# Keeping 64 instead of 87 weight blocks as bf16: convolution input and down-projection blocks are loaded as fp32 in every token block

## The chip, the cores and the metric

The kernel runs on all 8 cores of one Trainium2 chip, with no traffic between the cores: each core takes one prompt of 2048 tokens and four running streams of 64 tokens. The metric is the time of the slowest core on the device, in microseconds (us). The engines are TensorE (PE; its weight loads are PEld), VectorE (DVE), ScalarE (ACT), GpSimd (POOL) and SyncE (SP). POOL and SP also issue transfers (DMAs), which 16 DMA engines per core carry out.

## What the reference computes

One layer over the residual stream x, cut to its parts:

```
proj = x @ w_in                              # 1024 -> 11264: q k v g | conv B, C, x | two gates
q, k = rotary(q), rotary(k) / 16
o, S = retention(q, k, v, S0, 64)            # 4 heads, state S per head, chunk by chunk
r    = (silu(g) * rms_norm_per_head(o)) @ w_ret_out
u    = cc * cx                               # convolution input, 1024 channels
conv = w0*u[t-2] + w1*u[t-1] + w2*u[t]
c    = (cb * conv) @ w_conv_out
m    = sigmoid(gr) * r + sigmoid(gc) * c
h    = layer_norm(alpha * x + m @ w_o)
a, b = split(h @ w_up)                       # 1024 -> 2 * 2816
y    = layer_norm(alpha * h + (silu(a) * b) @ w_down)
```

All inputs and outputs are fp32; the kernel's matmuls take bf16.

## The kernel before

Each core's 2304 tokens are cut into three token blocks s = 0, 1, 2 of 768 tokens (six tiles of 128). Every token block runs through all the weights. Within a token block the stages are: the four retention heads (query and key projection, value and gate projection, scores, output, state update), in which projections of the next head and then of the convolution fill TensorE between the small matmuls; the rest of the convolution input projection (steps "CV", with the blocks X, C, B for four pairs of channel groups, TensorE line 850); the gated merge (steps "M", lines 862 and 873); the output projection (line 884); the up projection (steps "UP", line 901); the down projection (steps "DN", line 910, with the 11 blocks D 0 to D 10). In the second half of the down projection the query and key projections of the next token block's head 0 (line 768) are woven in between its tiles.

**Weights.** They are packed in DRAM into 93 blocks of 128 x 2048 fp32 (tensor wb, 1.05 MB each). In SBUF there are 12 places of 128 x 2048 bf16 (0.52 MB each, sb_W). A planner walks through the fixed order of steps: as soon as the last matmul that reads a place has been made, the next block in the queue of all blocks is loaded into it. So a load is always about 11 blocks ahead of its use. The loads are issued by POOL (line 1285) in that order, and turn fp32 into bf16 on the way.

**Copies as bf16.** In token block 0, SP also writes the bf16 form of a block back to DRAM (tensor w16, line 1345) at the step that first uses it, for 87 of the 93 blocks. Token blocks 1 and 2 then load the block from w16 at half the bytes. `stored_for_later(key)` says for which blocks this holds: before, for all but head 0's projections K, Q, V, G, which are loaded as fp32 in every token block. Where a place in token block 0 held a block that is written back, the next load into it also waits until that write has landed (`w16_out`).

The keys are turned by DMA transposes in token blocks 1 and 2 (SP, line 1364, into sb_kd), read by ScalarE at line 957; in token block 0 TensorE turns them. Token block 0 has no DMA transposes.

Of the kernel before, what the change touches and what calls it, by code (L numbers as in the profile page):

```python
# [13 lines left out]
D = 1024  # L14
# [164 lines left out]

def stored_for_later(key):  # L180

    return not (key[0] in ("K", "Q", "V", "G") and key[1] == 0)


def steps():
# [131 lines left out]
class Plan:  # L317


    def __init__(self, order, blocks):  # L320
# [19 lines left out]
        emptied = [None] * NWB  # L340
        holds = [None] * NWB
        fresh = {(0, key) for key in blocks if stored_for_later(key)}

        def load(step, most=NWB):
# [176 lines left out]
def build_program(cdec):  # L521
# [43 lines left out]
    with es:  # L565
# [703 lines left out]
        def pool_program(pool):  # L1269
            def load_weights(step):  # L1270
                for s, key in plan.loads.get(step, []):
                    if (s, key) == (0, ("K", 0)):
                        continue
                    place = plan.slot[s, key]
                    if plan.slot_before[s, key]:
                        g = plan.slot_before[s, key]
                        pool.wait_ge(*made(("V", 0, 0, g[2]) if g[0] == "V0" else g))
                        s0, key0 = plan.before_block[s, key]
                        if s0 == 0 and stored_for_later(key0):
                            pool.wait_ge(*w16_out[place].ev(key0))  # L1280
                    source = w_d
                    if s > 0 and stored_for_later(key):
                        pool.wait_ge(*w16_out[plan.slot[0, key]].ev(key))
                        source = w16_d
                    pool.do.dma_start(out=View(WR, place * 4096, 1, 2048, BF16)(0), in_=source[BLK[key]]).then_inc(*w_in[place].up((s, key)))  # L1285
# [195 lines left out]
```

## Time and profile before

| | |
|---|---|
| median of 3 runs | 1589.05 us |
| profiled execution | 1590.92 us |
| its span, core 7 (the slowest) | 1589.7 us |
| spans of the 8 cores | 1582.2 to 1589.7 us |
| TensorE busy | 1560.4 us, 98% of the span |
| granted TensorE clock | 0.997 to 0.999 of full speed |
| HBM read, written | 237.88 MB, 65.58 MB |

The profile is of one execution. Its time is 1.2 us above its span, and 1.9 us above the median of the runs. Matmuls overlap in their pipeline, so the mean duration of one is longer than the distance from one to the next; the pace of TensorE is read from the chain of work instead.

### The profile page before, as it was taken

What the parts mean: (1) busy time and instruction counts of PE and PEld (TensorE: products, weight loads), DVE (VectorE), ACT (ScalarE), POOL (GpSimd) and SP (SyncE); (2) the same over time, 40 slices, a digit from 0 to 9 for tenths busy, and PEclk for the clock granted to TensorE, in tenths of its full rate; (3) what the DMA queues carried; (4) which work ended last, traced back from release to release, by engine and by line L of the source; (5) the groups of instructions that cost most, each with busy time, mean ns of one, the idle gap of its engine ahead of it and who ended that gap; (6) DMA issues with size and microseconds to landing.
All of it is one profiled execution on the core that took longest, in us unless ns stands there. A gap on an engine that the chain in (4) does not pass through costs nothing.

```text
span 1589.7 us, 26954 instructions; the slowest of 8 cores (1582.2 to 1589.7 us)
## 1 busy us (share of the span) xinstructions
PE 1560.4 (98%) x9022; PEld 860.3 (54%) x9022; DVE 822.3 (52%) x1528; ACT 430.2 (27%) x857; POOL 258.1 (16%) x468
## 2 busy tenths in 40 slices
PE   5999999999999999999999999999999999999997
PEld 2555566655665444455665566544445566556654
DVE  2566673247322676668424732267666842473226
ACT  1555521112110045552111211004555221121100
POOL 2122211012010222221100211022222110121101
PEclk9999999999999999999999999999999999999999
DMA  9998899979999977457222643167756542235312
GB/s 187 204 216 187 193 224 210 209 155 186 214 217 220 235 253 175 137 135 239 78 99 93 180 165 107 54 129 254 186 150 149 180 136 94 94 119 160 106 41 80
DMA packets 113619, 256.18 MB, mean 161 GB/s; under 512 B 47696, under 2 KB 49360, under 8 KB 113488
## 3 DMA queue, kind: packets, MB, share of 16 engines
q0 software_dynamic: 40752, 149.70, 42.0%
q1 hardware_dynamic: 72160, 103.73, 21.1%
q8 instruction: 77, 1.26, 0.3%
q10 hardware_dynamic: 576, 1.05, 0.3%
q14 instruction: 54, 0.44, 0.1%
HBM read 237.88 MB, written 65.58 MB: 191 GB/s over the span
## 4 chain that ended last, share of the span: by engine, by line
PE 95%; DMA 3%; DVE 1%; issue 1%; POOL 0%; DVEq 0%; ACTq 0%; POOLq 0%; SPq 0%
PE P L901 22%; PE P L789 15%; PE P L850 12%; PE P L873 12%; PE P L910 9%; PE P L862 8%; PE P L768 7%; PE P L884 4%; PE P L841 2%; PE P L823 2%; DMA sb_W<-wb 1%; DMA sb_cst<-cs 1%; PE P L813 1%; PE P L778 1%; DMA sb_RA<-wb 1%
## 5 line engine op out<-in xcount | busy, mean ns | idle before, releaser
L901 PE MATMUL P<-sb_R,sb_W 128*128 128x384 bf16 x2112 | 345.7, 326 | 0.0
L901 PEld LDWEIGHTS P<-sb_R,sb_W 128*128 128x128 bf16 x2112 | 206.3, 98 | 136.0 <-issue 0.6
L789 PE MATMUL P<-sb_W,sb_xT 128*128 128x512 bf16 x1104 | 253.5, 379 | 0.0
L850 PE MATMUL P<-sb_xT,sb_W 128*128 128x384 bf16 x1152 | 195.7, 326 | 0.0
L789 PEld LDWEIGHTS P<-sb_W,sb_xT 128*128 128x128 bf16 x1104 | 106.9, 98 | 126.7 <-issue 2.8
L1285 POOL DMA_DIRECT2D sb_W<-w x174 | 95.7, 551 | 452.4 <-PE P L901 188.1
L768 PE MATMUL P<-sb_xT,sb_W 128*128 128x384 bf16 x768 | 143.7, 333 | 18.2 <-ACT sb_xT L937 9.7
L1190 DVE TENSOR_TENSOR sb_scr<-P,sb_scr 128x384 f32<-128x384 f32 x96 | 53.4, 557 | 196.1 <-PE P L862 164.7
L850 PEld LDWEIGHTS P<-sb_xT,sb_W 128*128 128x128 bf16 x1152 | 111.9, 98 | 77.9 <-issue 1.7
L1018 ACT ACTIVATE sb_scr<-P 128x384 f32<-128x384 f32 x132 | 64.7, 490 | 265.2 <-PE P L901 265.1
L873 PE MATMUL P<-sb_xT,sb_W 128*128 128x384 bf16 x768 | 133.1, 326 | 0.0
L862 PE MATMUL P<-sb_RA,sb_W 128*128 128x384 bf16 x768 | 132.7, 326 | 0.0
L1010 ACT ACTIVATE sb_scr<-P 128x384 f32<-128x384 f32 x96 | 46.7, 490 | 268.1 <-DVE sb_mT L1194 205.7
L768 PEld LDWEIGHTS P<-sb_xT,sb_W 128*128 128x128 bf16 x768 | 74.1, 99 | 76.8 <-issue 27.2
L1285 POOL DMA_DIRECT2D sb_W<-wb x104 | 57.2, 559 | 318.8 <-DMA w<-sb_W 98.5
L1133 DVE TENSOR_TENSOR sb_sTm<-P,sb_maskt 128x128 bf16<-128x128 f32 x72 | 20.9, 290 | 159.9 <-PE P L805 159.9
L862 PEld LDWEIGHTS P<-sb_RA,sb_W 128*128 128x128 bf16 x768 | 75.2, 98 | 50.3
L873 PEld LDWEIGHTS P<-sb_xT,sb_W 128*128 128x128 bf16 x768 | 75.1, 98 | 50.3
L942 ACT ACTIVATE sb_hset<-P 128x512 bf16<-128x512 f32 x72 | 42.8, 595 | 204.8 <-PE P L789 177.3
L993 ACT ACTIVATE sb_Sbf<-sb_St 128x512 bf16<-128x512 f32 x104 | 63.9, 630 | 79.2 <-DVE sb_St L1156 73.0
L1224 DVE TENSOR_TENSOR sb_mT<-P,sb_scr 128x384 bf16<-128x384 f32 x48 | 26.8, 557 | 98.0 <-PE P L901 98.0
L1156 DVE SCALAR_TENSOR_TENSOR sb_St<-sb_St,P 128x512 f32<-128x512 f32 x120 | 77.0, 683 | 0.3 <-issue 0.2
(103 smaller groups left out, 1750.6 us busy)
## 6 DMA issues: line engine op xcount, KB each, us to landing
sb_W<-w POOLq DMA_DIRECT2D x174, 512.0 KB, 5.1
sb_W<-wb POOLq DMA_DIRECT2D x104, 512.0 KB, 18.2
w<-sb_W SPq DMA_DIRECT2D x87, 512.0 KB, 13.9
sb_xres<-xp SPq DMA_DIRECT2D x16, 512.0 KB, 9.4
sb_xres<-sret SPq DMA_DIRECT2D x16, 512.0 KB, 5.7
ss_o<-sb_xres SPq DMA_DIRECT2D x16, 512.0 KB, 3.8
yp<-sb_RA SPq DMA_DIRECT2D x15, 512.0 KB, 4.7
sb_lnp<-lnp SPq DMA_DIRECT2D x12, 512.0 KB, 6.9
```

The costliest lines, as they stand in the source:

```text
L768: mm = pe.do.matmul(ps[:, 0:CW], wk(kc, hf * 128, hf * 128 + 128), xT[ci](kc), start=(kc == 0), stop=(kc == 7))
L789: mm = pe.do.matmul(ps[:, :], xT[chunk(t)](4 * kh + i, *xcols(t)), wk(i), start=(kh == 0 and i == 0), stop=(kh == 1 and i == 3))
L850: mm = pe.do.matmul(ps[:, 0:CW], wk(kc, c % 2 * 128, c % 2 * 128 + 128), xT[ci](kc), start=(kc == 0), stop=(kc == 7))
L862: mm = pe.do.matmul(ps[:, 0:CW], wk(i, c % 2 * 128, c % 2 * 128 + 128), goT[ci](8 * kh + i), start=(kh == 0 and i == 0), stop=(kh == 1 and ...
L873: mm = pe.do.matmul(ps[:, 0:CW], wk(kc, c % 2 * 128, c % 2 * 128 + 128), cvT(kc, ci * CW, ci * CW + CW) if name == "CO" else xT[ci](kc), s ...
L884: mm = pe.do.matmul(ps[:, :], mT(4 * kh + i, t * 128, t * 128 + 128), wk(i), start=(kh == 0 and i == 0), stop=(kh == 1 and i == 3))
L901: mm = pe.do.matmul(ps[:, 0:CW], wk(kc, j % 2 * 128, j % 2 * 128 + 128), hT(kc, ci * CW, ci * CW + CW), start=(kc == 0), stop=(kc == 7))
L910: mm = pe.do.matmul(ps[:, :], zT[j](0, t * 128, t * 128 + 128), wv(s, key, 4)(row), start=(i == 0), stop=(i == NJ - 1))
L993: act.do.activation(out=Sbf(a + hf), in_=St(2 * h + hf), func=AF.Copy).then_inc(*state_cast.up((s, h, t + 1)))
L1018: act.do.activation(out=into_scratch(st), in_=P[plan.bank[st]][:, 0:CW], func=AF.Silu).then_inc(free[plan.bank[st]], 1)
L1156: dve.do.scalar_tensor_tensor(out=St(a), in0=St(a), scalar=float(cdec[0, h]), in1=P[plan.bank[g]][:, :], op0=ALU.mult, op1=ALU.add).then_i ...
L1285: pool.do.dma_start(out=View(WR, place * 4096, 1, 2048, BF16)(0), in_=source[BLK[key]]).then_inc(*w_in[place].up((s, key)))
```

## The change

`stored_for_later` now also says no for the blocks X, C, B (12 blocks, convolution input) and D (11 blocks, down projection). Their 23 writes to w16 in token block 0 are gone, with the waits of later loads on these writes, and in token blocks 1 and 2 these blocks (46 loads in all) come from wb as fp32.

```diff
 def stored_for_later(key):
 
-    return not (key[0] in ("K", "Q", "V", "G") and key[1] == 0)
+    return not (key[0] in ("X", "C", "B", "D") or key[0] in ("K", "Q", "V", "G") and key[1] == 0)
```

The function is read at three places: by the planner (which blocks SP writes), by POOL's wait on the former content of a place, and by POOL's choice of source. In the order of instructions TensorE, VectorE and ScalarE have the same rows as before.

SP, the writes of weight blocks from the up projection to the end of the down projection of token block 0, with the first transposes and output rows behind them (w is w16):

```order
 L1345 DMA w<-sb_W 128x2048 x6
 L1338 DMA sb_lnp<-lnp 128x1024 x2
-L1345 DMA w<-sb_W 128x2048 x27
+L1345 DMA w<-sb_W 128x2048 x16
 L1364 DMA_TRANSPOSE sb_kd<-sb_hset 128x3x128 x2
 L1422 DMA yp<-sb_RA 128x1024 x3
```

The 11 writes of D blocks are gone from the end of that run; what follows on SP's queue is unchanged.

POOL, the loads from the up projection to the down projection of token block 1, between the two layer norms' root steps:

```order
 L1293 TENSOR_TENSOR sb_stat<-sb_stat,sb_ucar 128x1
-L1285 DMA sb_W<-w 128x2048 x23
-L1285 DMA sb_W<-wb 128x2048 x6
+L1285 DMA sb_W<-w 128x2048 x12
+L1285 DMA sb_W<-wb 128x2048 x17
 L1293 TENSOR_TENSOR sb_stat<-sb_stat,sb_ucar 128x1 x4
 L1285 DMA sb_W<-w 128x2048
```

The count and the places of the loads stay; 11 of them (D 0 to D 10) change their source from the bf16 copy to the fp32 original, and stand right ahead of the six fp32 loads for the next token block's head 0.

POOL, the first loads of convolution blocks in the heads of token block 1, before:

```order
L1285 DMA sb_W<-w 128x2048 x2
L1309 TENSOR_SCALAR sb_stat<-sb_stat,sb_vec 128x1
L1312 TENSOR_TENSOR sb_stat<-sb_stat,sb_ucar 128x1
L1285 DMA sb_W<-w 128x2048
L1309 TENSOR_SCALAR sb_stat<-sb_stat,sb_vec 128x1
L1312 TENSOR_TENSOR sb_stat<-sb_stat,sb_ucar 128x1
L1285 DMA sb_W<-w 128x2048 x2
```

and after:

```order
L1285 DMA sb_W<-w 128x2048
L1285 DMA sb_W<-wb 128x2048
L1309 TENSOR_SCALAR sb_stat<-sb_stat,sb_vec 128x1
L1312 TENSOR_TENSOR sb_stat<-sb_stat,sb_ucar 128x1
L1285 DMA sb_W<-wb 128x2048
L1309 TENSOR_SCALAR sb_stat<-sb_stat,sb_vec 128x1
L1312 TENSOR_TENSOR sb_stat<-sb_stat,sb_ucar 128x1
L1285 DMA sb_W<-wb 128x2048 x2
```

Nothing moved between the other POOL instructions (the ones on sb_stat belong to the RMS norm of the heads): X 0, C 0, then B 0 and X 1 stand where they stood, with another source.

## Rows read from the trace of the kernel before

**Rows 1.** The profile's first line.

```profile
span 1589.7 us, 26954 instructions; the slowest of 8 cores (1582.2 to 1589.7 us)
```

**Rows 2.** Waits of TensorE, core 7, 60 to 1580 us: total us, times, longest.

```profile
PE P L768 <- DMA sb_W<-wb: 1.6, 1, 1.6
```

**Rows 3.** The same view of core 6.

```profile
PE P L768 <- DMA sb_W<-wb: 2.7, 1, 2.7
```

**Rows 4.** Timeline of TensorE at that wait, core 7: start us, us, idle before.

```profile
532.11 1.46 PE L768 MATMUL P<-sb_xT,sb_W 128*128 128x384 bf16 x8 [1.63 <-DMA sb_W<-wb]
```

**Rows 5.** Chain that ended last, pieces of token blocks 0 and 1: start us, us.

```profile
387.19 102.70 PE P L901 x632
489.89 28.50 PE P L910 x132
518.99 12.88 DMA sb_W<-wb
...
905.31 102.70 PE P L901 x632
1008.01 33.24 PE P L910 x154
```

**Rows 6.** Issues on POOL, timeline, down projections of token blocks 0 and 1.

```profile
503.12 0.54 POOL L1285 DMA_DIRECT2D sb_W<-wb  x1 [4.09 <-DMA w<-sb_W]
518.99 1.07 POOL L1285 DMA_DIRECT2D sb_W<-wb  x2 [15.33 <-PE P L910]
...
1007.25 0.54 POOL L1285 DMA_DIRECT2D sb_W<-w  x1 [8.56 <-PE P L901]
1008.56 0.54 POOL L1285 DMA_DIRECT2D sb_W<-wb  x1 [0.78 <-PE P L901]
1037.05 2.65 POOL L1285 DMA_DIRECT2D sb_W<-wb  x5 [27.95 <-PE P L910]
```

**Rows 7.** First of the five loads issued from 1037.05 us on: us to landing.

```profile
DMA to landing us min/median/max: 7.1/7.1/7.1
```

**Rows 8.** DMA in 444 to 504 us: packets, MB, share; issues, median us to landing.

```profile
q0 software_dynamic: 1770, 6.46, 74.2%
q1 hardware_dynamic: 1770, 6.46, 28.5%
...
sb_W<-wb POOLq DMA_DIRECT2D x13, 512.0 KB, 19.4
w<-sb_W SPq DMA_DIRECT2D x13, 512.0 KB, 30.4
```

**Rows 9.** DMA in 960 to 1005 us.

```profile
q0 software_dynamic: 1184, 4.28, 29.9%
...
sb_W<-w POOLq DMA_DIRECT2D x8, 512.0 KB, 4.0
```

**Rows 10.** DMA in 1036 to 1058 us.

```profile
q0 software_dynamic: 720, 2.62, 74.1%
```

**Rows 11.** Stages: us, busy PE, PEld, DVE, ACT, POOL, granted clock, DMA share, GB/s.

```profile
640.00:720.00 80.00, 79.99 (x437) 40.40 (x436) 55.06 (x116) 43.44 (x88) 18.59 (x39) 1.00 0.51 143
960.00:1020.00 60.00, 60.00 (x353) 34.29 (x352) 13.35 (x23) 9.31 (x19) 5.37 (x10) 1.00 0.30 90
```

**Rows 12.** Timeline of POOL, the load of block B 3 in token block 1.

```profile
714.03 0.61 POOL L1285 DMA_DIRECT2D sb_W<-w  x1
```

**Rows 13.** Timeline of TensorE, first piece after the convolution input, token block 1.

```profile
765.91 2.28 PE L873 MATMUL P<-sb_xT,sb_W 128*128 128x384 bf16 x13
```

**Rows 14.** Timeline of SP, key transposes of head 3, token block 1.

```profile
660.76 2.43 SPq L1364 DMA_TRANSPOSE sb_kd<-sb_hset  x2
```

**Rows 15.** Timeline of ScalarE, the first read of what they turn.

```profile
683.56 0.50 ACT L957 ACTIVATE sb_kp<-sb_kd,sb_vec 128x256 bf16<-128x256 bf16 x1
```

**Rows 16.** Key transposes (line 1364) in 640 to 720 us.

```profile
DMA to landing us min/median/max: 2.3/5.1/6.0
```

**Rows 17.** Key transposes (line 1364) in 490 to 560 us.

```profile
DMA to landing us min/median/max: 2.4/11.1/20.2
```

## The prediction, made before the run

> **What bounds the kernel now.** I read the first line, then the waits of TensorE, then the chain, then the DMA queues stage by stage. The span is 1589.7 us [rows 1]. From 60 to 1580 us the slowest core's TensorE has one wait, 1.6 us long [rows 2], and it is a wait for a weight load; core 6 has the same one at 2.7 us [rows 3]. All else in that stretch is TensorE at its own pace, so two questions are left: does that wait go, and does any new one come. The pace itself doesn't depend on the weight traffic: the up projection takes 102.70 us for 632 matmuls in token block 0, with fp32 loads and writes beside it, and 102.70 us in token block 1, with bf16 loads alone [rows 5]. Also, the way from the start of one up projection to the next is 905.31 - 387.19 = 518.12 us. So the 16 DMA engines can be filled to the brim without slowing a matmul; only a load that lands late costs time.
>
> **What a load costs.** Engine time of one load is the queue's share times the window over the count. Block 0, up projection: 74.2% of 60 us over 13 fp32 loads = 3.4 us each; the 13 writes beside them take 28.5% of 60 over 13 = 1.3 us each [rows 8]. At the start of token block 2, 74.1% of 22 us over 5 fp32 loads = 3.3 us [rows 10]. Token block 1's bf16 loads: 29.9% of 45 us over 8 = 1.7 us [rows 9]. A converted load therefore asks for 1.7 us more of the engines. TensorE leaves far more room than that: a block is used by four groups of 8 matmuls at 102.70 / 632 = 0.1625 us, that is 5.2 us of TensorE for each load of 3.4 us.
>
> **Removed in token block 0: 23 writes.** 23 x 1.3 = 30 us of engine time go from the busiest part. TensorE waited for none of it, except at the one place. At the end of the down projection's first half five places come free together, and POOL issues the load of head 0's Q block at 518.99 us [rows 6]. It lands 12.88 us later, at 531.87 [rows 5], and TensorE, which wanted it at 532.11 - 1.63 = 530.48 us, waits [rows 4]. The wait is gone if the load lands within 530.48 - 518.99 = 11.5 us. The same load one token block later, issued at 1037.05 us [rows 6] with no writes around it, lands in 7.1 us [rows 7]. The 11 writes of D blocks, which SP issues during just this stage, are what the change takes away. The writes of the up projection's last blocks stay, and writes there take 30.4 us to land [rows 8], so some may still be under way at 519 us: about six of them and four loads are open at 504 us (30.4 and 19.4 us to landing, one issue each per 5.2 us), 6 x 1.3 + 4 x 3.4 = 22 us of work, done at about 526 us. That puts the load between 7.1 us and perhaps 10 us, under 11.5. The gain is 1.6 us on core 7, bounded by 0 and 1.6; I take 1.6, since the row at 1037 us is the nearest. Core 6 would gain 2.7, but it isn't the slowest. The waits of POOL on writes in front of its loads (4.09 us before the load at 503.12 [rows 6]) shorten too; they hold back nothing but loads that are early anyway: zero.
>
> **Added in token blocks 1 and 2: 46 loads from fp32.** The instructions are as many, on the same engine, in the same order, so issuing costs nothing new. What may cost is landing late. Two places:
>
> The D blocks. The shortest lead is that of the last, D 10, issued at 1007.25 us [rows 6] and first needed in the second half of the down projection, which starts a first half of 28.50 us [rows 5] after 1008.01, at 1036.5: 29.3 us ahead. Nine of the loads fall in 960 to 1020 us, where the DMA share is 0.30 [rows 11]; it becomes 0.30 + 9 x 1.7 / 60 = 0.55. In token block 0, at a share of 1.03 (74.2% + 28.5%), the same fp32 loads landed in 19.4 us [rows 8]. So even at that load D 10 has 10 us to spare. Behind D 10 stand K, one load at 1008.56, and nothing until 1037.05 [rows 6]; by then all D blocks have landed, so the Q block of token block 2 sees what it saw before. Cost: zero.
>
> X, C and B. Most of them are issued between 640 and 720 us in token block 1, at a share of 0.51 [rows 11]; eleven converted loads there make 0.51 + 11 x 1.7 / 80 = 0.74. The shortest lead is that of B 3, issued at 714.03 us [rows 12] and first used ten groups before the convolution input ends at 765.91 [rows 13], at 765.91 - 10 x 1.3 = 752.9: 38.9 us ahead, twice the 19.4 us. Cost: zero. Token block 2 repeats this.
>
> The change asks more of the memory. The 13 loads of 1.05 MB and 13 writes of 0.52 MB in the 60 us of [rows 8] make 20.4 MB, 341 GB/s for each core, with the engines at 1.03. The Trainium skill, "HBM Reference", section "Specifications (TRN2)", gives about 358 GB/s as a core's effective share; the trace agrees in so far as it stays 5% under it. By that figure alone an fp32 load would take at least 1.05 / 358 = 2.9 us (an estimate from that page) and the eleven D blocks 32 us, against 37 us by the row; both lie under the 57 us that TensorE spends on eleven blocks, and the sum would be the same.
>
> **The sum.** The profiled execution: 1590.92 - 1.6 + 0 = 1589.3 us. It stands 1.9 us above the median of the runs, so the median becomes 1589.05 - 1.6 = 1587.4 us.
>
> **Rivals.** (a) The wait stays, because the up projection's writes alone still hold the Q block back over 11.5 us. For it: they take 30.4 us to land. Against: 7.1 us in the quiet case, and half of the writes around 519 us are gone. Time: 1589 us.
>
> (b) Slower: the key transposes become late. In token blocks 1 and 2 SP has the keys turned by DMA on the same 16 engines. Head 3's transposes are issued until 660.76 + 2.43 = 663.2 us [rows 14], amid the converted loads, and ScalarE reads them at 683.56 us [rows 15]: 20.4 us of room, against at most 6.0 us to landing there [rows 16]. It decides from 20.4 us on, since ScalarE then stands still and TensorE runs out of free banks behind it. In the worst place of the trace, with the engines full, transposes took up to 20.2 us [rows 17], which just fits, and the stage will be at 0.74, not at 1. If they took twice this worst value, each of the two token blocks would lose 20 us: 1589 + 40 = 1629 us, 2.5% slower. Against it: the loads come one to three at a time. The Trainium skill, "DMA: Bandwidth & Descriptors", section "Queues, rings and completion order", says that each DMA engine takes turns between its queue rows, packet by packet; if so, a transpose doesn't stand behind whole loads, and the rows agree, in that it got through within 20.2 us while loads took about as long.
>
> (c) Slower, but little: fp32 loads by all eight cores run slower in these stages than they did in token block 0, say 9 us a block. Eleven D blocks then take 99 us against 57 us of TensorE plus 29 us of lead: 13 us late, in two token blocks 26 us: 1615 us, 1.6%. Nothing in the trace has a pace like that; block 0 holds 5.2 us with writes on top.
>
> (d) The change doesn't do what it says. The order of instructions has 23 writes less and the D, X, C, B loads with the other source, so this is out.
>
> A gain over 2% has no place to come from: beyond 60 us there are 1.6 us of waits in all, and what precedes 60 us is over before the first convolution block is used.
>
> **How the numbers follow.** Wait gone, nothing new: 0.73, 1587.4 us. (a) 0.20, 1589 us. (b) 0.02. (c), and smaller forms of (b) that cost 3 to 30 us, 0.05. The predicted time is 1587.4. Executions themselves scatter: two runs at 1588.34 and 1589.05, the profiled one at 1590.92, 2.6 us in all. From 1587.4 less this scatter to (a) plus it, the range is 1584.5 to 1591.8. About 2% is what a measurement of this kernel can tell from no change. Faster by over 2%: 0.01; within: 0.97; slower: 0.02, from (b).
>
> **What the changed profile would show.** TensorE's waits from 60 to 1580 us: empty, or under 1.6 us. The load at 519 us landing in 7 to 10 us. 46 more loads from wb, with no wait of TensorE on any; up projections still 102.70 us. DMA shares near 0.74 in 640 to 720 us and 0.55 in 960 to 1020 us. Key transposes to landing in 640 to 720 us below 15 us. HBM reads up by 46 x 0.52 = 24 MB, writes down by 12 MB. The prediction is wrong if a wait for sb_W or sb_kd turns up in token blocks 1 and 2, or if the matmuls' pace in the up projection differs between token blocks.

## The result, and the profile after

The changed kernel is 1% slower: its time is 1.0096 times that of the kernel before, 95% interval 1.0058 to 1.0134. It took 1601.5 to 1606.6 us in the three executions that count, where 1587.4 us was forecast and 1584.5 to 1591.8 us was the range. (Executions in which a whole die, cores 0 to 3 or 4 to 7, ran at a lower granted clock are left out of every time and ratio here and below, and where such a one was profiled, as for the blocks of heads 2 and 3, it is read on its other die.)

The first thing to look at is the spans of all the cores. The page's first line, and then the answer on the cores (span, mean granted clock):

```profile
span 1605.5 us, 26885 instructions; the slowest of 8 cores (1582.2 to 1605.5 us)
```

```profile
core 0: 1582.2 us, clock 0.998
core 1: 1584.5 us, clock 0.998
core 2: 1582.7 us, clock 0.998
core 3: 1585.9 us, clock 0.999
core 4: 1589.4 us, clock 0.997
core 5: 1605.5 us, clock 0.991
core 6: 1589.2 us, clock 0.997
core 7: 1582.2 us, clock 0.998
```

Five cores stand at 1582 to 1586 us, like those of the kernel before (1582.2 to 1589.7 us); core 5 is 23 us behind, and the slowest core is the time. In the two other executions it was core 2 instead, at 1602.9 and 1600.4 us. So the cost is an event that is rare on any one core and hits some core in each of the three, not a slower pace for all. (Cores 4 and 6 each hold a pause of TensorE in token block 2, 2.5 and 3.9 us, for which the profile names no cause.)

The waits of TensorE on core 5, from 60 to 1600 us, and those of ScalarE for the turned keys (total us, times, longest us):

```profile
PE P L813 <- ACT sb_hset L942: 14.6, 1, 14.6
PE P L820 <- ACT sb_Sbf L968: 1.9, 1, 1.9
```

```profile
ACT sb_kp L957 <- DMA sb_kd<-sb_hset: 20.4, 1, 20.4
```

[rows 2] had one wait there, 1.6 us, for a weight load. That wait is gone, as forecast, on all eight cores; the load behind it is now the first of five issued together, and the least landing time among the five is 5.1 to 7.0 us over the cores, 6.9 on core 5, against 12.88 in [rows 5]. In its place stands a wait for the key transposes of head 3 in token block 1. The timelines of SP and of ScalarE at that place, core 5, answer to [rows 14] and [rows 15]:

```profile
661.75 14.81 SPq L1364 DMA_TRANSPOSE sb_kd<-sb_hset  x2
```

```profile
700.13 0.51 ACT L957 ACTIVATE sb_kp<-sb_kd,sb_vec 128x256 bf16<-128x256 bf16 x1 [20.37 <-DMA sb_kd<-sb_hset]
```

Two transposes that SP issued in 2.43 us before now take 14.81 us to issue, and what ScalarE wanted at 700.13 - 20.37 = 679.76 us was there at 700.1. ScalarE works in order, so the value block's copy out of PSUM (line 942) waited behind the keys, and TensorE behind that copy.

The keys had little time left when their issue ended: 679.76 - (661.75 + 14.81) = 3.2 us, where the prediction had 20.4. Some 12.4 us of that went into the issue itself, and about 5 us into what stood ahead on SP's queue, the writes of two running states (line 1383, tensor ss_o). Their issue took 9.01 us, against 0.98 us on the same core before:

```profile
652.59 9.01 SPq L1383 DMA_DIRECT2D ss_o<-sb_xres  x2
```

The chain that ended last on core 5 leads through the same place (start us, us):

```profile
652.59 7.75 SPq L1383
661.75 10.61 SPq L1364
672.41 27.58 DMA sb_kd<-sb_hset
701.70 1.90 ACT sb_Sbf L968 x2
```

The landing of the transposes of line 1364 in 640 to 700 us, on core 5 and on core 0, counted from the start of their issue; [rows 16] had at most 6.0 us:

```profile
DMA to landing us min/median/max: 3.7/16.0/34.8
```

```profile
DMA to landing us min/median/max: 8.0/9.5/10.6
```

The last of the pair, on which the chain leads, took 27.58 us; the 34.8 us are those of the first, 10.61 us of them in its issue. Over the eight cores the longest landing in this stretch is 10.6, 14.1, 11.5, 28.1, 15.6, 34.8, 17.3 and 15.7 us, where no core of the kernel before has more than 6.1. So the transposes are slower on every core; only the miss is rare. Besides core 5 only core 3 waited for keys, 2.8 us in all.

Core 5 ends 23.3 us behind cores 0 and 7. Of these, 3.6 us are older than any load with another source: its first up projection starts at 385.07 us, that of core 0 at 381.50, and the distance was there at 38 us already. Between the first and the second up projection it loses 19.8 us to core 0, and after that nothing. The waits of TensorE make 14.6 + 1.9 = 16.5 us of the 19.8. The rest is in the stage's table (us, then busy PE, PEld, DVE, ACT, POOL, granted clock, DMA share, GB/s) and in TensorE's timeline behind the wait:

```profile
640.00:680.00 40.00, 39.99 (x214) 19.61 (x212) 26.69 (x54) 21.60 (x42) 9.09 (x18) 1.00 1.29 100
680.00:720.00 40.00, 23.53 (x115) 10.94 (x114) 12.99 (x29) 11.24 (x24) 3.56 (x8) 0.74 1.04 130
```

```profile
701.26 0.58 PE L813 MATMUL P<-sb_hset,sb_sTm 128*128 128x512 bf16 x1 [14.58 <-ACT sb_hset L942]
703.73 1.06 PE L820 MATMUL P<-sb_Sbf,sb_hset 128*64 128x512 bf16 x4 [1.89 <-ACT sb_Sbf L968]
704.73 2.74 PE L850 MATMUL P<-sb_xT,sb_W 128*128 128x384 bf16 x8
...
708.59 2.08 PE L850 MATMUL P<-sb_xT,sb_W 128*128 128x384 bf16 x8
...
712.23 1.46 PE L850 MATMUL P<-sb_xT,sb_W 128*128 128x384 bf16 x8
```

The granted clock, 1.00 in this stage of the kernel before, is 0.74 as a mean over 680 to 720 us. Behind the idle stretch of 14.6 us, eight matmuls take 2.74 us, close to twice the 1.46 us of a few us later: TensorE came back at the lower of its two levels (1.2 GHz; 0.50 granted in 700 to 705 us and 0.51 in 705 to 710) and then rose to 2.4 GHz again (1.00 in 710 to 715).

Now the DMA queues in 640 to 700 us: core 5 before, then core 5 and core 7 after (packets, MB written, share of 16 engines):

```profile
q1 hardware_dynamic: 7648, 3.67, 25.6%
q0 software_dynamic: 1152, 4.19, 22.9%
```

```profile
q1 hardware_dynamic: 5301, 2.19, 72.3%
q0 software_dynamic: 1060, 3.82, 56.2%
```

```profile
q0 software_dynamic: 1218, 4.42, 52.2%
q1 hardware_dynamic: 7503, 2.72, 41.4%
```

q0 holds POOL's weight loads, q1 what SP issues: transposes, states in and out. The change touches only q0's source here, and yet q1 became dear too. Its engine time per MB was 0.256 x 60 / 3.67 = 4.2 us; after, it is 0.414 x 60 / 2.72 = 9.1 us on core 7, which lost nothing, and 0.723 x 60 / 2.19 = 19.8 us on core 5. A part of this is another mix, as fewer of the large packets of the state writes fall in the window. Per packet it is 0.256 x 16 x 60 / 7648 = 32 ns before, and 53 and 131 ns after on cores 7 and 5.

Memory reads rose from 237.88 to 262.00 MB, writes fell from 65.58 to 53.52 MB, as forecast. The up projection's two pieces on core 5, token blocks 0 and 1, and the stage of the D blocks' loads there:

```profile
385.07 102.70 PE P L901 x632
...
921.15 102.70 PE P L901 x632
```

```profile
960.00:1020.00 60.00, 60.00 (x371) 36.14 (x370) 12.83 (x23) 11.29 (x23) 6.46 (x12) 1.00 0.56 105
```

### The profile page after: what moved, and what is told of

Read it like the earlier page. It is cut to its first block, busy times and chain, and to the rows that moved or that the text cites. A ratio compares the mean times of both kernels' runs of the same rounds, so it can differ in the third digit from the quotient of the medians.

```text
span 1605.5 us, 26885 instructions; the slowest of 8 cores (1582.2 to 1605.5 us)
## 1 busy us (share of the span) xinstructions
PE 1562.0 (97%) x9022; PEld 860.7 (54%) x9022; DVE 822.2 (51%) x1528; ACT 430.5 (27%) x857; POOL 257.2 (16%) x468
## 3 DMA queue, kind: packets, MB, share of 16 engines
HBM read 262.00 MB, written 53.52 MB: 197 GB/s over the span
## 4 chain that ended last, share of the span: by engine, by line
PE 92%; DMA 4%; SPq 1%; DVE 1%; issue 1%; POOL 0%; ACT 0%; DVEq 0%; ACTq 0%; POOLq 0%
PE P L901 21%; PE P L789 14%; PE P L850 12%; PE P L873 12%; PE P L910 9%; PE P L862 8%; PE P L768 7%; PE P L884 4%; PE P L841 2%; DMA sb_kd<-sb_hset 2%; PE P L823 1%; DMA sb_cst<-cs 1%; PE P L813 1%; SPq L1364 1%; DMA sb_W<-wb 1%
## 5 line engine op out<-in xcount | busy, mean ns | idle before, releaser
L1285 POOL DMA_DIRECT2D sb_W<-wb x150 | 83.0, 557 | 438.7 <-PE P L901 127.3
L1285 POOL DMA_DIRECT2D sb_W<-w x128 | 69.7, 547 | 323.6 <-PE P L873 135.4
L1293 POOL TENSOR_TENSOR sb_stat<-sb_stat,sb_ucar 128x1 f32<-128x1 f32 x36 | 38.6, 1073 | 240.3 <-DVE sb_stat L1110 240.3
## 6 DMA issues: line engine op xcount, KB each, us to landing
sb_W<-wb POOLq DMA_DIRECT2D x150, 512.0 KB, 12.4
```

## The experiments

All are told as a ratio to the kernel before, timed beside it. Each edits the line of `stored_for_later` unless said otherwise. The theories: A, fp32 loads that run beside the DMA transposes delay these; B, the added bytes cost wherever they are; C, the D blocks are at fault.

### Which blocks: four parts of the change

Only X, C, B:

```diff
-    return not (key[0] in ("K", "Q", "V", "G") and key[1] == 0)
+    return not (key[0] in ("X", "C", "B") or key[0] in ("K", "Q", "V", "G") and key[1] == 0)
```

> Only the 12 blocks X, C, B are left unstored and come as fp32; the 11 D blocks stay as before. Theory A (the cost comes from fp32 loads beside the DMA transposes of the keys in heads 2 and 3): slower than before by about as much as the whole change, ratio 1.007 to 1.012, one or two cores at 1595 us or more with a wait of ScalarE for sb_kd, the rest near 1583 us. Theory B (the cost comes from the added bytes as such, wherever they are): about half, 1.003 to 1.006. Theory C (the D blocks' fp32 loads are at fault, through the next token block's start): no difference to before, 0.998 to 1.002.

Measured: 1.0077 (1.0035 to 1.0120). Its ten runs show the event come and go: four took 1589.5 to 1590.1 us, the other six 1599.2 to 1611.6 us. The profiled one was among the four, and still ScalarE of core 5 waited 5.4 us for sb_kd in all; its landings there in 1157 to 1217 us (token block 2):

```profile
DMA to landing us min/median/max: 12.7/18.5/23.2
```

The ratio is where theory A had it, and C, which went up to 1.002, is out. B's 1.003 to 1.006 lies inside the interval, so the ratio alone doesn't rule B out; the run with 66 loads further down does.

Only D:

```diff
+    return not (key[0] == "D" or key[0] in ("K", "Q", "V", "G") and key[1] == 0)
```

> Only the 11 D blocks are left unstored; X, C, B stay as before. Theory A: no wait for sb_kd beyond 1 us; the 1.6 us wait for a weight load at the end of token block 0 is gone, every core at 1582 to 1588 us, ratio 0.997 to 1.000. Theory B: slower by 1.003 to 1.006. Theory C: slower by as much as the whole change, 1.007 to 1.012.

Measured: 0.9994 (0.9983 to 1.0005). No core waits for the weight load at the end of token block 0 any more and none for sb_kd; spans 1581.1 to 1587.4 us. The gain from the missing wait is real on each core and too small to be told in the time.

The first half of X, C, B, and the second half:

```diff
+    return not (key[0] in ("X", "C", "B") and key[1] < 2 or key[0] in ("K", "Q", "V", "G") and key[1] == 0)
```

> Only X, C, B of the first two pairs of channel groups (6 blocks) are left unstored; their loads are issued beside the key transposes of heads 2 and 3. Theory A: most of the cost is here, ratio 1.004 to 1.010, with a wait of ScalarE for sb_kd on some core. Theory B: a quarter of the cost, 1.001 to 1.004. If only the loads issued after the last key transposes matter: 0.998 to 1.002.

```diff
+    return not (key[0] in ("X", "C", "B") and key[1] >= 2 or key[0] in ("K", "Q", "V", "G") and key[1] == 0)
```

> Only X, C, B of the last two pairs of channel groups (6 blocks) are left unstored; their first loads are issued with or behind the last key transposes. Theory A: little, 0.999 to 1.003, waits for sb_kd under 2 us. Theory B: a quarter of the cost, 1.001 to 1.004, as for the first half.

Measured: 1.0031 (1.0005 to 1.0058) and 1.0004 (0.9994 to 1.0014). Four of the nine executions with the first half took 1595.1 to 1601.1 us, and none of the eight with the second over 1590.1. The first half came out a little below what A expected (1.004) and inside what B did (1.001 to 1.004), the second inside A and below B; the pair alone doesn't decide between them. Nor do the profiled executions, in which no core waits for sb_kd: the longest landing of the keys in 640 to 700 us is 15.2 us with the first half and 16.7 us with the second. The loads of the second half are issued from 671 us on, and so lengthen only head 3's later pair of transposes, which on core 5 of the kernel before has 696.21 - 671.64 = 24.6 us of room. The halves add up to 0.35%, the whole of X, C, B costs 0.77%, though the intervals are too wide to call that more than a sign that the cost rises faster than the number of loads. Of a wait that begins only beyond a room, that is to be expected.

### More fp32 loads, away from the transposes and beside them

```diff
+    return not (key[0] in ("UA", "UB", "D") or key[0] in ("K", "Q", "V", "G") and key[1] == 0)
```

> The 22 up-projection blocks and the 11 D blocks are left unstored, X, C, B stay as before: 66 more fp32 loads in token blocks 1 and 2, 20 more than in the change, but none while transposes are under way in the heads. Theory A (fp32 loads beside transposes are what costs): key transposes to landing as before, no wait for sb_kd, ratio 0.996 to 1.001. Theory B (added bytes as such): 1.010 to 1.020.

Measured: 0.9996 (0.9986 to 1.0006), median 1586.27 us. B expected 1.010 to 1.020. So 66 more fp32 loads cost nothing here, and theory B is out. The landings of the key transposes on core 5 in 640 to 700 us:

```profile
DMA to landing us min/median/max: 2.4/5.3/8.7
```

```diff
+    return not (key[0] in ("K", "Q", "V", "G") and key[1] != 1)
```

> The kernel before, in which the 12 blocks K, Q, V, G of heads 2 and 3 are left unstored and X, C, B, D stay stored: twelve fp32 loads per token block, issued beside the transposes of heads 0 and 1 instead of 2 and 3. If any fp32 load beside transposes costs, whatever block it brings: ratio 1.004 to 1.012, waits of ScalarE for sb_kd on some core in heads 1 to 3. If only the place in heads 2 and 3 is tight: 0.998 to 1.003.

Measured: 1.0117 (1.0097 to 1.0138). Twelve fp32 loads per token block again, but in heads 0 and 1, and here every one of the eight cores waits for sb_kd, once in each of token blocks 1 and 2. The waits on core 7, and its landings in 560 to 600 us:

```profile
ACT sb_kp L957 <- DMA sb_kd<-sb_hset: 21.5, 2, 11.0
```

```profile
DMA to landing us min/median/max: 14.9/15.4/16.0
```

The landings are no longer than those that head 3 bears. There is less room here: in the kernel before, core 7, the keys of head 1 are issued until 590.01 + 3.57 = 593.6 us and read at 606.03 us, 12.4 us later, against the 20.4 us of head 3. But most of the wait has another source. SP's timeline on core 7, the kernel before and then this one:

```profile
578.98 0.98 SPq L1383 DMA_DIRECT2D ss_o<-sb_xres  x2
588.97 0.89 SPq L1331 DMA_DIRECT2D sb_xres<-sret  x2
590.01 3.57 SPq L1364 DMA_TRANSPOSE sb_kd<-sb_hset  x2
```

```profile
574.09 1.45 SPq L1383 DMA_DIRECT2D ss_o<-sb_xres  x2
594.15 0.89 SPq L1331 DMA_DIRECT2D sb_xres<-sret  x2
595.19 5.94 SPq L1364 DMA_TRANSPOSE sb_kd<-sb_hset  x2
```

SP loads the next running state (line 1331) when the writes of the former one (line 1383) have landed, and the keys stand behind that load on its queue. From the writes to the keys it was 590.01 - 578.98 = 11.0 us, and is 595.19 - 574.09 = 21.1 us: the keys are issued 10.1 us late, of a wait of 10.47 us at this place. The writes took 9.1 us to land and now take 19.1 us (over cores 4 to 7 it is 8.8 to 10.8 us against 15.5 to 21.0), in a stretch without a DMA transpose. So fp32 loads delay plain writes too, and theory A, that it is the transposes that they delay, is too narrow.

### The conversion or the bytes

Plain loads into a tile that nobody reads, in the kernel before (an excerpt; the rest of them is issued behind the RMS root steps):

```diff
+                    if s > 0 and key[0] in ("X", "C", "B"):
+                        again.extend((key, i) for i in range(4))
+                        load_again(2)
+
+            def load_again(most):
+                for _ in range(min(most, len(again))):
+                    key, i = again.pop(0)
+                    sig = extra_in[i % 2]
+                    pool.wait_ge(sig.sem, sig.n)
+                    pool.do.dma_start(out=View(DUM, (i % 2) * 1024, 1, 512, BF16)(0), in_=w16_d[BLK[key], :, 512 * i:512 * i + 512]).then_inc(*sig.up((key, i, len(sig.at))))
```

> The kernel before, in which each bf16 load of an X, C, B block in token blocks 1 and 2 is followed by four plain loads of 128 x 512 bf16 (0.5 MB in all) into a small tile that nobody reads: as many bytes from memory as an fp32 load, but without a conversion. If the bytes disturb the transposes: key transposes of heads 2 and 3 to land in 7 to 20 us at the median on most cores, ratio 1.005 to 1.012. If it is the converting load: their median stays under 6 us and the ratio in 0.998 to 1.003.

Measured: 1.0339 (1.0316 to 1.0361), which answers another question than was asked. POOL waited for its own extra loads, VectorE for POOL's root step, and TensorE for VectorE; the waits in 640 to 720 us, core 1:

```profile
POOL sb_dum L1299 <- DMA sb_dum<-w: 36.5, 19, 5.7
DVE sb_lnp L1172 <- POOL sb_stat L1326: 32.2, 5, 10.7
```

The time is no evidence; that nobody waited for sb_kd is only a hint, since the stage ran slower. So it was made again, with the extra loads only behind each RMS root step (24 per token block), where POOL nearly always finds the former ones landed (again an excerpt):

```diff
+                    if s > 0 and key[0] in ("X", "C", "B") and key[1] < 2:
+                        again.extend((key, i) for i in range(4))
...
+                    load_again(2)
```

> The kernel before, in which 24 plain loads of 128 x 512 bf16 per token block (3.1 MB, as much as six fp32 loads read more) go into a small tile that nobody reads; two are issued behind each RMS root step of heads 2 and 3 in token blocks 1 and 2, so that POOL has no landing to wait for. It is the unconverted twin of the run in which the first half of X, C, B came as fp32 (ratio 1.0031). If the converting load is what slows the transposes: key transposes in 640 to 700 us at most 8 us to landing on every core, ratio 0.998 to 1.002. If bytes do it: medians of 5 to 9 us and maxima of 12 to 15 us on some cores, ratio 1.002 to 1.006.

Measured: 0.9999 (0.9988 to 1.0010). The landings of the key transposes in 640 to 700 us on the worst core of this kernel (core 4), and then on the worst core (core 6) with the first half of X, C, B as fp32, which reads the same number of bytes from memory:

```profile
DMA to landing us min/median/max: 3.1/5.5/8.4
```

```profile
DMA to landing us min/median/max: 2.8/8.3/15.2
```

The 8.4 us are just over the 8 us that were expected at most. The queue of the transposes on core 4 in the same stretch:

```profile
q1 hardware_dynamic: 9884, 4.21, 33.3%
```

That is 0.333 x 16 x 60 / 9884 = 32 ns per packet, as in the kernel before; with half of X, C, B as fp32 it is 39 ns on core 6. The same bytes without conversion leave the transposes nearly alone, though they even write more into SBUF. One difference was not removed: a row of the extra loads is 1 KB, that of an fp32 block 8 KB as read and 4 KB as written.

### Are late keys the whole way to the loss

The keys of all token blocks turned by TensorE, in the changed kernel and in the one before (an excerpt; ScalarE's read and SP's transposes of the keys go with it):

```diff
-                elif k == "KT" and st[1] == 0:
+                elif k == "KT":
...
-            return keyed.ev((s, h, t)) if s > 0 else taken(("KT", s, h, t))
+            return taken(("KT", s, h, t))
```

> The changed kernel, with the keys of token blocks 1 and 2 turned by TensorE as in token block 0 instead of by DMA (96 more matmuls of 128x128 at about 0.06 us: 6 us more of TensorE). If the late key transposes are the whole way by which the change costs time, the scatter between cores goes: every core near 1582 + 6 = 1588 us, the slowest at 1588 to 1594 us, ratio 1.001 to 1.005, and no core with a wait over 3 us between 60 and 1580 us. If the fp32 loads cost by another way too, the slowest core stays at 1600 us or more.

> The kernel before, with the keys turned by TensorE in all token blocks: the baseline for the changed kernel with the same edit (ratio 1.0036). If the late key transposes are the whole cost of the change, this is as slow as that one, 1.002 to 1.005. If some cost of the fp32 loads is left there, this is nearer to 1.000.

Measured: 1.0036 (1.0021 to 1.0050) for the changed kernel and 1.0029 (1.0018 to 1.0041) for the one before. The 1% of the change is down to 0.07%, which is less than the intervals can tell, and the spread of the cores in the profiled execution is gone: 1586.9 to 1590.3 us. The fp32 loads are all still there. So the wait for late keys is the way by which the time is lost, up to what the intervals leave, some 0.2% either way.

The gated outputs turned by TensorE, the keys left on DMA, again in both kernels:

```diff
 def by_dma(s):
-    return () if s == 0 else tuple(range(NT))
+    return ()
```

> The changed kernel, with the gated outputs of token blocks 1 and 2 turned by TensorE instead of by DMA (192 more matmuls of 128x128, about 12 us more of TensorE in all); the key transposes stay on DMA. If the key transposes are late because fp32 loads and the output transposes together choke the DMA engines, they land in under 8 us at the median and nobody waits for sb_kd: slowest core 1592 to 1600 us. If fp32 loads alone delay them, their median stays at 7 to 20 us and the slowest core is at 1605 us or more.

> The kernel before, with the gated outputs turned by TensorE in all token blocks: the baseline for the changed kernel with the same edit (ratio 1.0068). If there the fp32 loads cost nothing once the output transposes are gone, this stands at 1.006 to 1.009, the price of the 192 matmuls; if they cost half of the 1%, this stands at 1.001 to 1.004.

Measured: 1.0068 (1.0049 to 1.0087) and 1.0072 (1.0056 to 1.0089). Here too the change costs nothing beyond its baseline. Landings of the keys in the changed kernel so edited, core 4, 640 to 700 us:

```profile
DMA to landing us min/median/max: 2.3/7.2/14.8
```

Without the output transposes the fp32 loads still lengthen the keys' landing, to 14.8 us at most in this stretch and 15.7 us in token block 2 (1157 to 1217 us), where the kernel before with the same edit has at most 7.2, but not beyond the room, and no core waits for sb_kd. The expectation came half true: nobody waits, but in token block 2 the median is 11.3 to 12.6 us on four of the cores, where under 8 was expected if it takes both. So fp32 loads alone make the keys slower, and past the room of head 3 they were seen only with the output transposes beside them. With the 12.4 us of head 1 the same landings would be late without them (not run).

## Why the prediction was wrong

**What bounds the kernel, and the pace.** Right. The up projection is 102.70 us as before.

**The wait at the end of token block 0.** Right: forecast gone, and gone on all cores, in the changed kernel and with D alone. Its load was forecast to land in 7 to 10 us; the least landing of its group is 5.1 to 7.0 us over the cores, a little better. (The 22 us of work under way at 504 us add up to 6 x 1.3 + 4 x 3.4 = 21.4, which changes nothing.)

**The D blocks.** Right: cost zero by D alone (0.9994), DMA share 0.55 forecast, 0.56 and 0.53 measured on cores 5 and 7.

**X, C and B: the step that failed.** The prediction took "Cost: zero" from the leads of the weight blocks, and priced the stage by adding: 0.51 + 11 x 1.7 / 80 = 0.74. The share of 1.7 us per converted load came from [rows 8], [rows 9] and [rows 10], where hardly a transpose is under way. Beside the transposes the costs don't add. Core 7 after, one that lost nothing:

```profile
640.00:720.00 80.00, 79.99 (x446) 41.26 (x445) 56.34 (x121) 41.95 (x86) 19.28 (x39) 1.00 1.03 114
```

1.03, not 0.74. Cores 0, 1 and 2, which lost nothing either, are at 1.06, 0.79 and 0.91, at 135 to 141 GB/s. The weight blocks themselves were never late, as said (their leads of 29 and 39 us held). What came late were the keys: 2.8 and 20.4 us of wait in ScalarE on cores 3 and 5, 16.5 us of it passed on to TensorE on core 5. The prediction's own sign, key transposes to landing below 15 us, failed on five of the eight cores.

**Rival (b) was what happened**, in the place it named: the keys of head 3, ScalarE standing still, TensorE behind it. Its weight, 0.02, rests on four points that were off.

- It took 20.2 us, the longest landing of [rows 17], as the worst of the trace, "which just fits" into 20.4 us. That is the best of the eight cores. The others, in the same stretch of the same profile, have 21.3 to 24.9 us, all over the room; core 1:

```profile
DMA to landing us min/median/max: 6.1/15.5/24.9
```

- It took that stretch as what a full DMA can do. It holds four key transposes and no output transposes; with both beside fp32 loads, 34.8 us came.
- It took the room of 20.4 us as fixed. Slow transposes are also slow to issue (14.81 us for 2.43), and so is what stands before them on SP's queue, which left 3.2 us.
- It priced the event for all cores and in both token blocks, 40 us, where in this profile it comes to one core and costs 19.8 us there, close to the 20 us that it gave for one token block.

It had 0.02, and 0.05 stood for lesser forms together with another rival, and so the range left out just what occurred. The chance should have come from asking how often the largest of eight cores, each with several such places, exceeds a limit that seven of them already exceeded in the worst row.

**The two rules.** The traffic in the bad stretch on core 5 is small: 6.06 MB written, and the fp32 loads' 3.82 MB read twice over, 9.9 MB in 60 us or 165 GB/s, half of the 341 GB/s that token block 0 held. So memory bandwidth is not what ran out. The Trainium skill, "HBM Reference", section "Specifications (TRN2)", gives about 358 GB/s per core, and the trace is far below it. As for the engines' taking turns between queue rows packet by packet (the Trainium skill, "DMA: Bandwidth & Descriptors", section "Queues, rings and completion order"): the trace neither refutes nor needs it, but it gave no protection. A transpose is hundreds of small packets (6752 of under 512 B for the 13 transposes issued in 640 to 700 us, core 5 before), and taking turns is no bound if each turn gets longer, as the 32, 53 and 131 ns per packet say it did.

**Open.** Why a converting load makes the packets of the transposes longer was not settled. Shown is that the delay needs the conversion rather than the bytes (up to the shorter rows of the twin), and no miss was seen in head 3 without the output transposes beside it (four executions). Plain state writes are delayed as well; whether by the conversion or by the bytes no run separates. Why one core is hit and not its neighbour is open too. No version was found that is faster than both kernels by more than the measurement tells: D alone, or D with the up projection, unstored, stand at 0.9994 and 0.9996.

## What to carry to other kernels

Price a moved or lengthened transfer together with whatever else is in flight in the same stretch; durations read in a stretch with another mix don't add up. Where some work has room r before somebody waits, and the worst row already comes near r, the chance of a miss is that of the worst of all cores and places, and one miss is the time of the whole chip. Keep DMAs that convert types away from stretches of DMA transposes, and away from writes for which the queue that issues the transposes waits. Turning by an engine removes the risk, but cost 0.3% (keys) or 0.7% (outputs) here by itself, so it saves something only where the loads must stay. The same loads elsewhere were free. And read a worst row on every core before it bounds anything.

## What the runs showed of the hardware that was not expected

- Converting loads beside DMA transposes: the engine time of the queue with the transposes rose from 32 ns per packet to 53 and, on one core, 131, while the rate moved fell from 132 to 101 GB/s on that core.
- Converting loads beside plain writes: two state writes of 0.52 MB each took 9.1 us to land on core 7, and 19.1 us with the blocks of heads 2 and 3 as fp32.
- The miss is of chance: the kernel with only X, C, B as fp32 took 1589.5 to 1611.6 us, and cores 0, 1, 5 and 7 were hit in its different executions.
- SP is held up too: issuing two transposes took 2.43 us before and up to 14.81 us after.
- An idle stretch of 14.6 us cost TensorE more than its length: eight matmuls took 2.74 us behind it, 1.46 us some 8 us later.
